# W_up's factors cast and subtracted whole instead of in two halves, in a hybrid decoder layer on one core

## The chip, the cores and the metric

One Trainium2 chip, one of its cores. The metric is the time of one launch on the device in microseconds (us), lower is better. A core has TensorE (PE, matmuls; PEld is its weight load), VectorE (DVE), ScalarE (ACT), GpSimd (POOL) and SyncE (SP, which here only issues DMAs), each with an instruction queue of its own, ordered among themselves by semaphores.

## The reference

One layer of a decoder: forgetting attention, then an MLP, on 512 prompt tokens and 8 x 4 sample tokens (544 together), all in float32. The part that matters here is the MLP:

```python
def sq_relu_mlp(x, g, w_up, w_down):
    h = rms_norm(x, g) @ w_up
    return jnp.square(jax.nn.relu(h)) @ w_down
# D_MODEL = 2048, D_FF = 8192, T = 544 tokens
# hp = hp + sq_relu_mlp(hp, mlp_norm[i], w_up[i], w_down[i]), the same for hs
```

## The kernel before, in words

Everything runs transposed: features lie on the partitions, the 544 tokens along the free axis. Every float32 product is three matmuls: each operand is split into a high part in a reduced format (fp32r, made by a cast on ACT) and a low part (the difference, made by a subtraction on VectorE), and high x low, high x high and low x high are added up in PSUM. For a weight the high part goes to `w_hi` and the rest to `w_lo`.

The kernel goes through the QKV projection, the attention, the output projection (W_o), W_up and W_down. Outside W_up a weight unit is 8 blocks of 128 x 128 (1024 elements a partition): SP loads it into one of four slots of `w_raw`, ACT casts it whole (`split`, L763), VectorE subtracts it whole (L1141), into one of the two places of `w_hi` and `w_lo`, and TensorE does 48 matmuls with it (L1686, L1687, L1690).

**W_up** is done by a Strassen-like scheme (seven products in place of eight). Two row blocks of 128 hidden features, two halves of the 2048 inputs and two halves of the 544 tokens (272) make a *quad*; there are NQ = 32. A quad has four blocks of W_up, A11, A12, A21, A22, each 128 x 1024 in `w_raw`, and seven products, in the order P1, P2, P5, P4, P6, P3, P7 (named 0 to 6 in that order). The W operand of a product is its *factor*: A11 for P1, A12 for P2, A22 for P4, and sums for the others, made by VectorE: sum1 = A21 + A22 for P5, sum2 = A11 - sum1 for P6, sum4 = A12 + sum2 for P3, all three in the same buffer `s_sum`, and sum3 = A21 - A11 in `s_diff` for P7 (L1519, L1523, L1532, L1528). As sum2 and sum4 overwrite `s_sum`, they wait until the subtraction of the factor before has been made (sum2 for P5's, sum4 for P6's, sum1 of the next quad for P3's).

Each factor is again cast on ACT (`cast`, L990) and subtracted on VectorE (`rest`, L1508), here **in two halves** of 512 elements. `w_hi` and `w_lo`, two places of 1024 elements, are a ring of four half places. The half numbered n of 14 in quad q is cast once TensorE has used the half four before it (`act.wait_ge(a_used, QH * q + n - 3)`), and TensorE (`product`, L1955) waits for each half of 12 matmuls (L1965, L1967, L1968) for `a_lo`. The token operands (b11, t1, b21, t2, b22, n4, t3, each with a high and a low part) are made once, in and around quad 0; t3's low part is made by GpSimd (L752).

The sequence on each engine is written out by hand. In a steady quad q ACT does: the casts of P1, the square of C11 of quad q-1 (L1004), the first half of P2, the copy of P7's result of quad q-1 out of PSUM (`take_x`, L1000), second half of P2, P5, first half of P4, the copy of P1's result, second half of P4, P6 (then the copy of P5's result), P3, first half of P7, the copy of P6's result, second half of P7, three squares. VectorE does: P1's subtractions, sum1, P2's, three adds (C12, C22, C21 of quad q-1, L1542), P5's, half of P4's, sum2, the other half, sum3, P6's, the add of C11, sum4, three relus (L1548), P3's, P7's, one relu. The squares lie in `t_buf`, and SP stores them to `u_rows` in DRAM (L563); an add into `t_buf` waits until the store of the quad before has landed. In quad 1 VectorE also has the reciprocal of the RMS norm (L1609), between P2's and P5's subtractions.

SP issues, in each quad, the store of C11, then the four loads of the next quad's blocks (L558): A11 and A21 wait for sum3, A22 for P4's subtraction, A12 for sum4; then three stores. After quad 31 the W_down stage begins, with whole units.

Of the kernel before, what the change touches and what calls it, by code (L numbers as in the profile page):

```python
# [9 lines left out]
ALU = mybir.AluOpType  # L10
# [6 lines left out]
def fox_layer(nc, x_prompt, x_sample, cache_k, cache_v, cache_logf, page_table, attn_norm, w_qkv, q_norm,  # L17
# [33 lines left out]
    with ExitStack() as ctx:  # L51
# [304 lines left out]
        P1, P2, P5, P4, P6, P3, P7 = range(7)  # L356
        QH = 14
        A21, A22, A11, A12 = range(4)
        C11, C12, C22, C21 = range(4)
        X, Z, Y, W = range(4)  # L360

        def w_half(w, r):
            return w[:, r // 2, (r % 2) * 4:(r % 2) * 4 + 4]

        def factor(n):

            src = {P1: w_raw[:, A11], P2: w_raw[:, A12], P4: w_raw[:, A22], P7: s_diff}.get(n // 2, s_sum)
            return src[:, (n % 2) * 4:(n % 2) * 4 + 4, :]

# [30 lines left out]
        def _(sp):  # L400
# [148 lines left out]
            def load_factor(q, a):  # L549

                if q == 0:
                    sp.wait_ge(w_lo_made, U_D - 4 + (a - 2) % 4 + 1)
                elif a == A22:
                    sp.wait_ge(a_lo, QH * (q - 1) + 2 * P4 + 2)
# [22 lines left out]
            def load_down(j, m):  # L577
                u = U_D + KC * j + m
                if u < U_D + 4:
                    if u % 4 == A22:  # L580
                        sp.wait_ge(a_lo, QH * (NQ - 1) + 2 * P4 + 2)
# [175 lines left out]
        def _(act):  # L757
# [212 lines left out]
            def cast(q, n):  # L970

                if QH * q + n < 4:
                    act.wait_ge(unit_used, U_D - 1 + n // 2)
                else:
                    act.wait_ge(a_used, QH * q + n - 3)
                if n == 2 * P1:
                    act.wait_ge(quad_loaded[A11], 16 * (q + 1))
                elif n == 2 * P2:
                    act.wait_ge(quad_loaded[A12], 16 * (q + 1))
                elif n == 2 * P4:  # L980
                    act.wait_ge(quad_loaded[A22], 16 * (q + 1))
                elif n == 2 * P5:
                    act.wait_ge(a_sum, 4 * q + 1)
                elif n == 2 * P6:
                    act.wait_ge(a_sum, 4 * q + 2)
                elif n == 2 * P7:
                    act.wait_ge(a_sum, 4 * q + 3)
                elif n == 2 * P3:
                    act.wait_ge(a_sum, 4 * q + 4)
                nc.scalar.copy(w_half(w_hi, (QH * q + n) % 4), factor(n)).then_inc(a_hi, 1)  # L990

# [31 lines left out]


            cast(0, 0)
            cast(0, 1)
            after_even(7)
            cast(0, 2)
            cast(0, 3)
            after_odd(7)  # L1030
            cast(0, 4)
            t2_cast(7)
            n4_cast(7)
            cast(0, 5)
            cast(0, 6)
            take_x(0, 0)
            cast(0, 7)
            for p in range(4):
                b22_cast(p)
            cast(0, 8)  # L1040
            cast(0, 9)
            t3_cast(0)
            t3_cast(1)
            take_x(0, 1)
            cast(0, 10)
            cast(0, 11)
# [4 lines left out]
            cast(0, 12)  # L1051
            take_x(0, 2)
            cast(0, 13)
            act.wait_ge(ssq_ready, 2)
# [82 lines left out]
        def _(dve):  # L1137
# [372 lines left out]
            def rests(q, unit):  # L1510
                rest(q, 2 * unit)
                rest(q, 2 * unit + 1)

            def sum1(q):
                if q:
                    dve.wait_ge(a_lo, QH * (q - 1) + 2 * P3 + 2)
                dve.wait_ge(quad_loaded[A21], 16 * (q + 1))
                dve.wait_ge(quad_loaded[A22], 16 * (q + 1))
                nc.vector.tensor_tensor(s_sum[:], w_raw[:, A21], w_raw[:, A22], ALU.add).then_inc(a_sum, 1)  # L1519

            def sum2(q):
                dve.wait_ge(a_lo, QH * q + 2 * P5 + 2)
                nc.vector.tensor_tensor(s_sum[:], w_raw[:, A11], s_sum[:], ALU.subtract).then_inc(a_sum, 1)  # L1523

            def sum3(q):
                if q:
                    dve.wait_ge(a_lo, QH * q)
# [47 lines left out]


            rests(0, P1)
            after_even(7)
            o_add(KC - 1)
            rests(0, P2)  # L1580
            b21_rest(7)
            sum1(0)
            t2_rest(7)
            n4_sum(7)
            rests(0, P5)
            n4_rest(7)
            rests(0, P4)
            sum2(0)
            t3_diff(0)
            t3_diff(1)  # L1590
            rests(0, P6)
            for p in range(4):
# [3 lines left out]
            for p in range(2, 5):  # L1596
                t3_diff(p)
            rests(0, P3)
            for p in range(5, UC):
# [3 lines left out]
            add(0, C11)  # L1603
            rests(0, P7)
            rests(1, P1)
            sum1(1)
            rests(1, P2)
            dve.wait_ge(std_ready, 2)
# [52 lines left out]
        def _(pe):  # L1661
# [293 lines left out]
            def product(i, k, n, bank, hi, lo, start, made=None):  # L1955

                for h in range(2):
                    pe.wait_ge(a_lo, 2 * QH * i + (QH * k + 2 * n + h + 1))
                    r = (QH * k + 2 * n + h) % 4
                    wh, wl = w_half(w_hi, r), w_half(w_lo, r)  # L1960
                    out = quad_bank(k, bank)
                    for c in range(4 * h, 4 * h + 4):
                        if made is not None:
                            pe.wait_ge(made, c + 1)
                        pe.matmul(out, wh[:, c % 4], lo[:, c], start=start and c == 0, stop=False,  # L1965
                                  skip_group_check=not start)
                        pe.matmul(out, wh[:, c % 4], hi[:, c], start=False, stop=False, skip_group_check=not start)  # L1967
                        ins = pe.matmul(out, wl[:, c % 4], hi[:, c], start=False, stop=c == UC - 1,  # L1968
                                        skip_group_check=not start)
                    ins.then_inc(a_used, 1)  # L1970

# [101 lines left out]
```

## Time and profile before

| | us |
|---|---|
| median of 3 runs (lowest, highest) | 2260.63 (2255.12, 2263.93) |
| the profiled execution | 2260.23 |
| its span, first to last instruction | 2258.6 |
| TensorE busy | 2186.7 |
| VectorE busy | 1233.0 |
| ACT busy | 836.6 |
| W_up, first to last matmul of it | about 770 to 1461 |

The profile is of one execution. Times in its rows count from the span's start. A row of the groups gives line, engine, operation, destination<-sources, shapes and count; a row in order of time gives start, duration, engine, line, operation, and in brackets the idle time before it and what ended it. Matmuls overlap, so a matmul lasts 0.29 us and the next starts 0.13 later; on ACT and VectorE too an operation's listed end lies some 0.1 us after the next one's start. Idle time of an engine that is not the bottleneck costs nothing by itself.

### The profile page before, as it was taken

To read this page: it belongs to the slowest core of one execution; us is meant where nothing else is said; L and a number is where in the kernel's file an instruction comes from. 1 tells how busy PE (TensorE), PEld (TensorE's weight loads), DVE (VectorE), ACT (ScalarE), POOL (GpSimd) and SP (SyncE) were. 2 spreads that over 40 slices of the span, in tenths; PEclk is the share of its full clock that TensorE was granted. 3 is DMA by queue.
4 is the path that set the end of the run, shared out by engine and by line. 5 is a ranking of instruction groups with operands and counts; after the bars stand their busy time and mean duration, and the time that the engine had idled before them with its cause. 6 is when DMAs were issued, how large, how long until landed. Compare 5 with 4: busy or idle time off the path is not lost.

```text
span 2258.6 us, 42813 instructions
## 1 busy us (share of the span) xinstructions
PE 2186.7 (97%) x17481; PEld 2131.8 (94%) x17481; DVE 1233.0 (55%) x1905; ACT 836.6 (37%) x1495; POOL 205.1 (9%) x241
## 2 busy tenths in 40 slices
PE   6999998998899999999999999999999999999998
PEld 5999996676899999999999999999999999999998
DVE  5456666555433787777777777733333343333331
ACT  4233333555322455555555555512212221221212
POOL 5310002443101310000000000000000000000000
PEclk9999999999999999999999999999999999999999
DMA  4333225872333154454454454544333333334223
GB/s 129 92 87 92 84 80 177 266 237 78 94 86 91 48 134 114 122 141 114 121 141 113 122 141 113 163 141 131 94 115 111 104 114 102 123 94 122 84 85 97
DMA packets 420200, 265.45 MB, mean 118 GB/s; under 512 B 19376, under 2 KB 389552, under 8 KB 420096
## 3 DMA queue, kind: packets, MB, share of 16 engines
q1 hardware_dynamic: 417760, 263.06, 40.1%
q0 software_dynamic: 2336, 1.05, 0.3%
q8 instruction: 59, 0.97, 0.2%
q14 instruction: 45, 0.37, 0.0%
HBM read 238.96 MB, written 25.10 MB: 117 GB/s over the span
## 4 chain that ended last, share of the span: by engine, by line
PE 89%; DVE 4%; ACT 2%; SPq 2%; issue 1%; POOL 1%; DMA 1%; POOLq 0%; ACTq 0%; DVEq 0%
PE ps L1686 18%; PE ps L1687 18%; PE ps L1690 18%; PE ps L1965 10%; PE ps L1968 9%; PE ps L1967 9%; PE ps L1810 1%; PE ps L1834 1%; POOL tmp_c L686 1%; PE ps L1881 1%; PE ps L1863 1%; PE ps L1821 1%; PE ps L1848 1%; ACT sprob L878 0%; SPq L425 0%
## 5 line engine op out<-in xcount | busy, mean ns | idle before, releaser
L1141 DVE TENSOR_TENSOR w_lo<-w_raw,w_hi 128x1024 fp32r<-128x1024 f32 x210 | 258.4, 1230 | 691.6 <-ACT w_hi L763 691.3
L1686 PE MATMUL ps<-u_lo,w_hi 128*128 128x272 f32 x2048 | 556.3, 289 | 3.1 <-DVE w_lo L1141 3.1
L1687 PE MATMUL ps<-u_hi,w_hi 128*128 128x272 f32 x2048 | 553.9, 288 | 0.0
L763 ACT CAST w_hi<-w_raw 128x1024 fp32r<-128x1024 f32 x210 | 219.9, 1047 | 869.4 <-PE ps L1690 865.6
L1690 PE MATMUL ps<-u_hi,w_lo 128*128 128x272 f32 x2048 | 425.6, 289 | 0.0
L1686 PEld LDWEIGHTS ps<-u_lo,w_hi 128*128 128x128 f32 x2048 | 386.9, 189 | 3.4 <-issue 3.3
L1687 PEld LDWEIGHTS ps<-u_hi,w_hi 128*128 128x128 f32 x2048 | 385.2, 188 | 0.0
L1686 PE MATMUL ps<-act_lo,w_hi 128*128 128x272 f32 x1312 | 359.8, 291 | 10.6 <-DVE w_lo L1141 8.5
L1687 PE MATMUL ps<-act_hi,w_hi 128*128 128x272 f32 x1312 | 357.0, 290 | 0.0
L1690 PEld LDWEIGHTS ps<-u_hi,w_lo 128*128 128x128 f32 x2048 | 320.2, 188 | 0.0
L1690 PE MATMUL ps<-act_hi,w_lo 128*128 128x272 f32 x1312 | 274.2, 290 | 0.0
L1686 PEld LDWEIGHTS ps<-act_lo,w_hi 128*128 128x128 f32 x1312 | 250.1, 191 | 11.5 <-issue 7.8
L1687 PEld LDWEIGHTS ps<-act_hi,w_hi 128*128 128x128 f32 x1312 | 249.2, 190 | 0.0
L1965 PE MATMUL ps<-b_lo,w_hi 128*128 128x272 f32 x768 | 223.8, 291 | 3.8 <-issue 3.5
L1965 PE MATMUL ps<-t_lo,w_hi 128*128 128x272 f32 x768 | 223.0, 290 | 4.3 <-issue 2.3
L1968 PE MATMUL ps<-b_hi,w_lo 128*128 128x272 f32 x768 | 223.4, 291 | 0.0
L1968 PE MATMUL ps<-t_hi,w_lo 128*128 128x272 f32 x768 | 222.2, 289 | 0.0
L1967 PE MATMUL ps<-b_hi,w_hi 128*128 128x272 f32 x768 | 222.2, 289 | 0.0
L1967 PE MATMUL ps<-t_hi,w_hi 128*128 128x272 f32 x768 | 221.2, 288 | 0.0
L1690 PEld LDWEIGHTS ps<-act_hi,w_lo 128*128 128x128 f32 x1312 | 206.9, 190 | 0.0
L990 ACT CAST w_hi<-s_sum 128x512 fp32r<-128x512 f32 x192 | 116.1, 621 | 176.7 <-PE ps L1968 103.6
L1508 DVE TENSOR_TENSOR w_lo<-w_raw,w_hi 128x512 fp32r<-128x512 f32 x192 | 132.8, 694 | 82.9 <-ACT w_hi L990 82.8
(226 smaller groups left out, 3398.6 us busy)
## 6 DMA issues: line engine op xcount, KB each, us to landing
w_raw<-in_w_up SPq DMA_DIRECT2D x128, 512.0 KB, 5.9
w_raw<-in_w_down SPq DMA_DIRECT2D x128, 512.0 KB, 3.8
w_raw<-in_w_qkv SPq DMA_DIRECT2D x48, 512.0 KB, 3.7
u_rows<-t_buf SPq DMA_DIRECT2D x128, 136.0 KB, 2.3
u_raw<-u_rows SPq DMA_DIRECT2D x32, 544.0 KB, 4.7
w_raw<-in_w_o SPq DMA_DIRECT2D x32, 512.0 KB, 3.8
v_page<-in_cache_v SPq DMA_DIRECT2D x64, 256.0 KB, 5.0
k_low<-in_cache_k SPq DMA_DIRECT2D x32, 256.0 KB, 4.4
```

Source lines behind the costliest of these rows:

```text
L686: nc.gpsimd.tensor_tensor(tmp_c[:, 0, :], tmp_c[:, 0, :], tmp_b[:, c % 2, :], ALU.add).then_inc(sq_added, 1)
L763: nc.scalar.copy(w_hi[:, k % 2], w_raw[:, k % 4]).then_inc(w_hi_made, 1)
L990: nc.scalar.copy(w_half(w_hi, (QH * q + n) % 4), factor(n)).then_inc(a_hi, 1)
L1141: nc.vector.tensor_tensor(w_lo[:, k % 2], w_raw[:, k % 4], w_hi[:, k % 2], ALU.subtract).then_inc(w_lo_made, 1)
L1508: nc.vector.tensor_tensor(w_half(w_lo, r), factor(n), w_half(w_hi, r), ALU.subtract).then_inc(a_lo, 1)
L1686: pe.matmul(out[:, a, :], wh, l[:, cols], start=start, stop=False)
L1687: pe.matmul(out[:, a, :], wh, h[:, cols], start=False, stop=False)
L1690: ins = pe.matmul(out[:, a, :], wl, h[:, cols], start=False, stop=stop)
L1810: pe.matmul(ps[:, SCORE_BANK + u % 2, 0:w], kq[:, NKV + n, t * P:w], kq[:, n // GRP, 0:w], start=True, stop=True).then_inc(score_done, 1)
L1965: pe.matmul(out, wh[:, c % 4], lo[:, c], start=start and c == 0, stop=False, skip_group_check=not start)
L1967: pe.matmul(out, wh[:, c % 4], hi[:, c], start=False, stop=False, skip_group_check=not start)
L1968: ins = pe.matmul(out, wl[:, c % 4], hi[:, c], start=False, stop=c == UC - 1, skip_group_check=not start)
```

## The change

The casts and subtractions of W_up's factors are made whole, 1024 elements each, as those of the other weights: 7 casts and 7 subtractions a quad in place of 14. The ring is of two whole places: unit n of a quad is cast once unit n-2 is used, and TensorE waits once for its whole factor. `a_hi` and `a_lo` count units (QU = 7); `a_used` still counts halves (QH = 14). Where a copy or a sum stood between the two halves of a factor, it now stands ahead of the whole (the copies of P7's and of P6's result, ahead of the casts of P2 and P7; sum2, ahead of P4's subtraction) or behind it (the copy of P1's result, now behind P5's cast and ahead of P4's). In quad 0 the operations between halves are placed in the same way.

```diff
-        QH = 14
+        QU, QH = 7, 14
...
-        def w_half(w, r):
-            return w[:, r // 2, (r % 2) * 4:(r % 2) * 4 + 4]
-
         def factor(n):
 
-            src = {P1: w_raw[:, A11], P2: w_raw[:, A12], P4: w_raw[:, A22], P7: s_diff}.get(n // 2, s_sum)
-            return src[:, (n % 2) * 4:(n % 2) * 4 + 4, :]
+            return {P1: w_raw[:, A11], P2: w_raw[:, A12], P4: w_raw[:, A22], P7: s_diff}.get(n, s_sum)
...
             def cast(q, n):
 
-                if QH * q + n < 4:
-                    act.wait_ge(unit_used, U_D - 1 + n // 2)
+                if QU * q + n < 2:
+                    act.wait_ge(unit_used, U_D - 1 + n)
                 else:
-                    act.wait_ge(a_used, QH * q + n - 3)
+                    act.wait_ge(a_used, QH * q + 2 * n - 2)
...
-                nc.scalar.copy(w_half(w_hi, (QH * q + n) % 4), factor(n)).then_inc(a_hi, 1)
+                nc.scalar.copy(w_hi[:, (QU * q + n) % 2], factor(n)[:]).then_inc(a_hi, 1)
...
             for q in range(1, NQ):
-                cast(q, 0)
-                cast(q, 1)
+                cast(q, P1)
                 if q > 1:
                     square_u(q - 1, C11)
-                cast(q, 2)
                 take_x(q - 1, 3)
-                for n in range(3, 7):
-                    cast(q, n)
+                cast(q, P2)
+                cast(q, P5)
                 take_x(q, 0)
-                for n in range(7, 10):
-                    cast(q, n)
+                cast(q, P4)
+                cast(q, P6)
                 if q == 1:
                     square_u(0, C11)
                 take_x(q, 1)
-                for n in range(10, 13):
-                    cast(q, n)
+                cast(q, P3)
                 take_x(q, 2)
-                cast(q, 13)
+                cast(q, P7)
                 for i in (C12, C22, C21):
                     square_u(q - 1, i)
...
             def rest(q, n):
-                dve.wait_ge(a_hi, QH * q + n + 1)
-                r = (QH * q + n) % 4
-                nc.vector.tensor_tensor(w_half(w_lo, r), factor(n), w_half(w_hi, r), ALU.subtract).then_inc(a_lo, 1)
+                dve.wait_ge(a_hi, QU * q + n + 1)
+                k = (QU * q + n) % 2
+                nc.vector.tensor_tensor(w_lo[:, k], factor(n)[:], w_hi[:, k], ALU.subtract).then_inc(a_lo, 1)
...
             def sum4(q):
-                dve.wait_ge(a_lo, QH * q + 2 * P6 + 2)
+                dve.wait_ge(a_lo, QU * q + P6 + 1)
...
             for q in range(1, NQ):
                 if q > 1:
-                    rests(q, P1)
+                    rest(q, P1)
                     sum1(q)
-                    rests(q, P2)
+                    rest(q, P2)
                 for i in (C12, C22, C21):
                     add(q - 1, i)
-                rests(q, P5)
-                rest(q, 2 * P4)
+                rest(q, P5)
                 sum2(q)
-                rest(q, 2 * P4 + 1)
+                rest(q, P4)
                 sum3(q)
-                rests(q, P6)
+                rest(q, P6)
                 add(q, C11)
                 sum4(q)
                 for i in (C12, C22, C21):
                     relu(q - 1, i)
-                rests(q, P3)
-                rests(q, P7)
+                rest(q, P3)
+                rest(q, P7)
                 relu(q, C11)
...
             def product(i, k, n, bank, hi, lo, start, made=None):
 
-                for h in range(2):
-                    pe.wait_ge(a_lo, 2 * QH * i + (QH * k + 2 * n + h + 1))
...
+                pe.wait_ge(a_lo, 2 * QU * i + (QU * k + n + 1))
+                r = (QU * k + n) % 2
+                out = quad_bank(k, bank)
+                for c in range(UC):
...
+                    if c % 4 == 3:
+                        ins.then_inc(a_used, 1)
```

The other waits on `a_lo` (sum1, sum2, sum3, the loads of A22) are rewritten in the same way and stand for the same events.

## Rows read from the trace of the kernel before

**Rows 1.** The page: busy time, the chain by engine, half subtractions (mean ns of one).

```profile
PE 2186.7 (97%) x17481; PEld 2131.8 (94%) x17481; DVE 1233.0 (55%) x1905; ACT 836.6 (37%) x1495; POOL 205.1 (9%) x241
...
PE 89%; DVE 4%; ACT 2%; SPq 2%; issue 1%; POOL 1%; DMA 1%; POOLq 0%; ACTq 0%; DVEq 0%
...
L1508 DVE TENSOR_TENSOR w_lo<-w_raw,w_hi 128x512 fp32r<-128x512 f32 x192 | 132.8, 694 | 82.9 <-ACT w_hi L990 82.8
```

**Rows 2.** A steady quad: length, busy PE, PEld, DVE, ACT, POOL, clock, DMA, GB/s.

```profile
1100.92:1122.11 21.19, 21.19 (x170) 21.19 (x169) 16.49 (x27) 10.93 (x22) 0.00 (x0) 1.00 0.47 126
```

**Rows 3.** Waits in 800 to 1463 us: who waited for whom, total, times, longest.

```profile
ACT w_hi L990 <- DVE s_sum L1532: 60.3, 30, 2.0
...
PE ps L1965 <- DVE w_lo L1508: 1.5, 2, 1.3
```

**Rows 4.** ACT in order of time: a whole cast, then parts of the steady quad.

```profile
746.02 1.05 ACT L763 CAST w_hi<-w_raw 128x1024 fp32r<-128x1024 f32 x1 [5.01 <-PE ps L1690]
...
1101.13 0.39 ACT L1000 COPY c_buf<-ps 128x272 f32<-128x272 f32 x1 [0.89 <-PE ps L1968]
1101.41 0.62 ACT L990 CAST w_hi<-w_raw 128x512 fp32r<-128x512 f32 x1
...
1110.21 0.62 ACT L990 CAST w_hi<-s_sum 128x512 fp32r<-128x512 f32 x1 [0.89 <-PE ps L1968]
...
1113.12 1.14 ACT L990 CAST w_hi<-s_sum 128x512 fp32r<-128x512 f32 x2 [2.01 <-DVE s_sum L1532]
```

**Rows 5.** VectorE in order of time: a whole subtraction, then the steady quad around sum4.

```profile
747.10 1.23 DVE L1141 TENSOR_TENSOR w_lo<-w_raw,w_hi 128x1024 fp32r<-128x1024 f32 x1 [4.83 <-ACT w_hi L763]
...
1111.47 0.43 DVE L1542 TENSOR_TENSOR t_buf<-ps,c_buf 128x272 f32<-128x272 f32 x1
1111.82 1.22 DVE L1532 TENSOR_TENSOR s_sum<-w_raw,s_sum 128x1024 f32<-128x1024 f32 x1
1112.95 1.14 DVE L1548 SCALAR_TENSOR_TENSOR t_buf<-t_buf,tmp_c 128x272 f32<-128x272 f32 x3
1114.01 1.28 DVE L1508 TENSOR_TENSOR w_lo<-s_sum,w_hi 128x512 fp32r<-128x512 f32 x2
```

**Rows 6.** TensorE in order of time: last matmul of P5, first of P4.

```profile
1109.88 0.29 PE L1968 MATMUL ps<-t_hi,w_lo 128*128 128x272 f32 x1
1110.01 0.29 PE L1965 MATMUL ps<-n_lo,w_hi 128*128 128x272 f32 x1
```

**Rows 7.** Quad 1 in order of time, all engines: its start, reciprocal, P5, store, P3.

```profile
802.29 0.28 PE L1965 MATMUL ps<-b_lo,w_hi 128*128 128x272 f32 x1
...
804.03 3.55 DVE L1609 RECIPROCAL tmp_c<-tmp_c 128x544 f32<-128x544 f32 x1
...
809.02 1.28 DVE L1508 TENSOR_TENSOR w_lo<-s_sum,w_hi 128x512 fp32r<-128x512 f32 x2
...
809.99 0.29 PE L1967 MATMUL ps<-t_hi,w_hi 128*128 128x272 f32 x1
...
813.61 0.43 ACT L1004 ACTIVATE t_buf<-t_buf 128x272 f32<-128x272 f32 x1
...
816.00 0.44 DVE L1542 TENSOR_TENSOR t_buf<-ps,c_buf 128x272 f32<-128x272 f32 x1 [1.01 <-DMA u_rows<-t_buf]
...
819.38 0.36 PE L1965 MATMUL ps<-b_lo,w_hi 128*128 128x272 f32 x1 [0.28 <-DVE w_lo L1508]
```

**Rows 8.** Quad 0 in order of time: TensorE's idle time before P5 and P3, GpSimd.

```profile
778.50 0.36 PE L1965 MATMUL ps<-t_lo,w_hi 128*128 128x272 f32 x1 [2.31 <-issue]
...
792.24 0.57 PE L1965 MATMUL ps<-b_lo,w_hi 128*128 128x272 f32 x1 [3.51 <-issue]
...
793.85 7.90 POOL L752 TENSOR_TENSOR t_lo<-t_raw,t_hi 128x272 fp32r<-128x272 f32 x6 [5.77 <-ACT t_hi L968]
```

**Rows 9.** The page: DMA issues of W_up's blocks, KB each, median us to landing.

```profile
w_raw<-in_w_up SPq DMA_DIRECT2D x128, 512.0 KB, 5.9
```

**Rows 10.** The stretch of P3 in quad 0, columns as in rows 2.

```profile
792.24:797.80 5.56, 5.56 (x24) 5.56 (x25) 5.56 (x11) 5.54 (x13) 3.95 (x3) 0.50 1.18 298
```

More of the change, by code:

```diff
@@ L553, in load_factor @@
                 elif a == A22:
-                    sp.wait_ge(a_lo, QH * (q - 1) + 2 * P4 + 2)
+                    sp.wait_ge(a_lo, QU * (q - 1) + P4 + 1)
                 else:
@@ L580, in load_down @@
                     if u % 4 == A22:
-                        sp.wait_ge(a_lo, QH * (NQ - 1) + 2 * P4 + 2)
+                        sp.wait_ge(a_lo, QU * (NQ - 1) + P4 + 1)
                     else:
@@ L970, in cast @@
             def cast(q, n):
-                if QH * q + n < 4:
-                    act.wait_ge(unit_used, U_D - 1 + n // 2)
-                else:
-                    act.wait_ge(a_used, QH * q + n - 3)
-                if n == 2 * P1:
+                if QU * q + n < 2:
+                    act.wait_ge(unit_used, U_D - 1 + n)
+                else:
+                    act.wait_ge(a_used, QH * q + 2 * n - 2)
+                if n == P1:
                     act.wait_ge(quad_loaded[A11], 16 * (q + 1))
-                elif n == 2 * P2:
+                elif n == P2:
                     act.wait_ge(quad_loaded[A12], 16 * (q + 1))
-                elif n == 2 * P4:
+                elif n == P4:
                     act.wait_ge(quad_loaded[A22], 16 * (q + 1))
-                elif n == 2 * P5:
+                elif n == P5:
                     act.wait_ge(a_sum, 4 * q + 1)
-                elif n == 2 * P6:
+                elif n == P6:
                     act.wait_ge(a_sum, 4 * q + 2)
-                elif n == 2 * P7:
+                elif n == P7:
                     act.wait_ge(a_sum, 4 * q + 3)
-                elif n == 2 * P3:
+                else:
                     act.wait_ge(a_sum, 4 * q + 4)
-                nc.scalar.copy(w_half(w_hi, (QH * q + n) % 4), factor(n)).then_inc(a_hi, 1)
+                nc.scalar.copy(w_hi[:, (QU * q + n) % 2], factor(n)[:]).then_inc(a_hi, 1)
             def take_x(q, j):
@@ L1022, in _ @@
             n4_cast(6)
-            cast(0, 0)
-            cast(0, 1)
+            cast(0, P1)
             after_even(7)
-            cast(0, 2)
-            cast(0, 3)
+            cast(0, P2)
             after_odd(7)
-            cast(0, 4)
+            cast(0, P5)
             t2_cast(7)
             n4_cast(7)
-            cast(0, 5)
-            cast(0, 6)
+            cast(0, P4)
             take_x(0, 0)
-            cast(0, 7)
             for p in range(4):
                 b22_cast(p)
-            cast(0, 8)
-            cast(0, 9)
+            cast(0, P6)
             t3_cast(0)
@@ L1044, in _ @@
             take_x(0, 1)
-            cast(0, 10)
-            cast(0, 11)
+            cast(0, P3)
             for p in range(4, UC):
@@ L1050, in _ @@
                 t3_cast(p)
-            cast(0, 12)
             take_x(0, 2)
-            cast(0, 13)
+            cast(0, P7)
             act.wait_ge(ssq_ready, 2)
@@ L1505, in rest @@
             def rest(q, n):
-                dve.wait_ge(a_hi, QH * q + n + 1)
-                r = (QH * q + n) % 4
-                nc.vector.tensor_tensor(w_half(w_lo, r), factor(n), w_half(w_hi, r), ALU.subtract).then_inc(a_lo, 1)
-            def rests(q, unit):
-                rest(q, 2 * unit)
-                rest(q, 2 * unit + 1)
+                dve.wait_ge(a_hi, QU * q + n + 1)
+                k = (QU * q + n) % 2
+                nc.vector.tensor_tensor(w_lo[:, k], factor(n)[:], w_hi[:, k], ALU.subtract).then_inc(a_lo, 1)
             def sum1(q):
                 if q:
-                    dve.wait_ge(a_lo, QH * (q - 1) + 2 * P3 + 2)
+                    dve.wait_ge(a_lo, QU * (q - 1) + P3 + 1)
                 dve.wait_ge(quad_loaded[A21], 16 * (q + 1))
@@ L1521, in sum2 @@
             def sum2(q):
-                dve.wait_ge(a_lo, QH * q + 2 * P5 + 2)
+                dve.wait_ge(a_lo, QU * q + P5 + 1)
                 nc.vector.tensor_tensor(s_sum[:], w_raw[:, A11], s_sum[:], ALU.subtract).then_inc(a_sum, 1)
@@ L1574, in _ @@
             n4_rest(6)
-            rests(0, P1)
+            rest(0, P1)
             after_even(7)
             o_add(KC - 1)
-            rests(0, P2)
+            rest(0, P2)
             b21_rest(7)
@@ L1584, in _ @@
             n4_sum(7)
-            rests(0, P5)
+            rest(0, P5)
             n4_rest(7)
-            rests(0, P4)
+            rest(0, P4)
             sum2(0)
@@ L1590, in _ @@
             t3_diff(1)
-            rests(0, P6)
+            rest(0, P6)
             for p in range(4):
@@ L1597, in _ @@
                 t3_diff(p)
-            rests(0, P3)
+            rest(0, P3)
             for p in range(5, UC):
@@ L1603, in _ @@
             add(0, C11)
-            rests(0, P7)
-            rests(1, P1)
+            rest(0, P7)
+            rest(1, P1)
             sum1(1)
-            rests(1, P2)
+            rest(1, P2)
             dve.wait_ge(std_ready, 2)
@@ L1955, in product @@
             def product(i, k, n, bank, hi, lo, start, made=None):
-                for h in range(2):
-                    pe.wait_ge(a_lo, 2 * QH * i + (QH * k + 2 * n + h + 1))
[L1959 to L1970, printed above, removed]
+                pe.wait_ge(a_lo, 2 * QU * i + (QU * k + n + 1))
+                r = (QU * k + n) % 2
+                out = quad_bank(k, bank)
+                for c in range(UC):
+                    if made is not None:
+                        pe.wait_ge(made, c + 1)
+                    pe.matmul(out, w_hi[:, r, c], lo[:, c], start=start and c == 0, stop=False,
+                              skip_group_check=not start)
+                    pe.matmul(out, w_hi[:, r, c], hi[:, c], start=False, stop=False, skip_group_check=not start)
+                    ins = pe.matmul(out, w_lo[:, r, c], hi[:, c], start=False, stop=c == UC - 1,
+                                    skip_group_check=not start)
+                    if c % 4 == 3:
+                        ins.then_inc(a_used, 1)
             def quad(i, k, first=False):
```

2 lines of the change are left out of this document (1 added, 1 removed).

## The prediction

> **What bounds the kernel now.** I read the page first: TensorE is busy 97% of the span and the chain that ended last is 89% TensorE, with VectorE at 4% and ACT at 2% [rows 1]. So the two engines that the change relieves do not set the time on the whole; the question is only whether they keep up in the stage that it touches. The table by stretch shows one steady quad, 21.19 us: TensorE is busy all of it, VectorE 16.49, ACT 10.93 [rows 2]. A quad is 7 units of 24 matmuls, so a unit is 21.19/7 = 3.03 us. The waits say the same from the other side: over some 30 quads TensorE waited for VectorE's W factors 1.5 us in all, while ACT waited 60.3 us, 2.0 in each quad, for the fourth sum, and nobody behind it was late for that [rows 3]. Each factor is ready well before its matmuls.
>
> **What it removes.** Per unit, two casts of 512 elements and two subtractions of 512 become one of each. Two half casts back to back take 1.14 us, a whole one 1.05 (the down stage has them); two half subtractions 1.28, a whole one 1.23 [rows 4, 5]. That takes about 0.1 us off ACT and 0.05 off VectorE per unit, some 20 and 10 us over 224 units, and all of it lies beside matmuls. TensorE has the same matmuls and one wait less per unit. Matmuls follow each other at 0.13 us across a boundary as within a unit [rows 6], so there is nothing in that wait to win. I cost this side at nothing; the cover is TensorE's own 21.19 us.
>
> **What it costs.** The ring keeps its bytes, but it is now two places instead of four. Before, half n could be cast once half n-4 was used: three halves, 4.5 us, to make one half. Now unit n is cast once unit n-2 is used, and it must be whole before unit n-1 ends: one unit, 3.03 us. So I walk the steady quad, time counted from the start of the unit before.
>
> Hand-overs: TensorE to ACT 0.20 (unit starts at 1110.01, cast at 1110.21), ACT to VectorE 0.03 (cast ends 747.07, subtraction starts 747.10), VectorE to ACT 0.08 (sum ends 1113.04, cast 1113.12). On one engine the next operation starts before the listed end of the last: 1.13 after a sum of 1.22 (1111.82 to 1112.95) and so 1.14 after a subtraction of 1.23, 0.35 after an add or a relu (three relus from 1112.95, the next at 1114.01), 0.28 after a copy of c_buf (1101.13 to 1101.41), 0.95 after a whole cast by the same 0.1 [rows 4 to 6]. TensorE resumes with a penalty: in quad 1 the half factor was ready at 809.71 (809.02 and a half's 0.69), and the second matmul came at 809.99, where its regular place is 0.13 after the unit's start; 809.99 - 809.71 - 0.13 = 0.15 [rows 1, 7]. So a factor ready later than 3.03 - 0.15 = 2.88 stalls TensorE.
>
> P1, P5, P4 and P6: 0.20 + 1.05 + 0.03 + 1.23 = 2.51, slack 0.37, if VectorE is free at 1.28. The sums queued between them end their slot at 1.28 + 1.14 + 1.14 = 3.56, which is 0.53 in the next unit, before 1.28. P2: ACT first copies c_buf for the quad before, released by the same event, 0.28 more: 2.79, slack 0.09. P7: the same copy, but P3's delay, below, gives it slack. The places between are filled by three adds (1.05) and three relus (1.05), which also end before the next subtraction.
>
> P3 is the one that fails. Its cast needs sum4, sum4 needs the subtraction of P6 (they share s_sum), and P6's cast now needs all of P5 used, which is P4's start. From there: cast of P6 ends 1.25; its subtraction starts 1.28; the add for C11 2.42; sum4 2.77 to 3.99; cast of P3 4.07 to 5.12; its subtraction 5.15 to 6.38; plus 0.15, 6.53. TensorE has 2 x 3.03 = 6.05 until then. **Stall 0.48 us in each steady quad.** Before, the same chain started half a unit earlier on both halves and had a half factor less to finish, with cast P3 at 1113.12, 3.11 after P4's start, where the walk now has 4.07. The chain starts afresh at every P4, so nothing is made up later. Quads 2 to 31: 30 x 0.48 = 14.4 us.
>
> Quad 1: VectorE does the reciprocal of rstd (3.55 us) between P2's subtraction and P5's. From the quad's start (802.29 before): subtraction of P2 at 1.56, reciprocal at 2.70, relu at 6.25, adds to 7.65, subtraction of P5 to 8.88, +0.15 = 9.03 against 6.05 due. P4 starts at 12.06, P6's cast at 12.26, followed on ACT by the square that the first store waits for: 12.26 + 0.95 + 0.43 = 13.64. Square's end to the add released by that store was 1.96 before (814.04 to 816.00): add at 15.60, sum4 15.95 to 17.17, P3's cast 17.25 to 18.30, its subtraction 18.33 to 19.56, +0.15 = 19.71 [rows 7]. Before, P3 started at 819.38 with 0.07 of restart in it, 17.16 after the quad's start. Difference 2.55, taken as 2.6 us.
>
> Quad 0: P5 waits for a whole cast and subtraction behind sum1 instead of a half, about 1.2 us later, but TensorE idles 3.5 us before P3 there, which takes it up. P3 itself starts about 1.1 later. P7 then ends when GpSimd has made t3_lo, 7.90 us of work from 793.85 [rows 8]; that work hangs on ACT casts behind P3's, some 0.3 us later. I take 0.3, between 0.1 and 1.5.
>
> Loads and stores: A11, A21 and A22 are issued about 0.7 us later and A12 about 1 us (they wait for sum3 and sum4); w_up lands 5.9 us after issue [rows 9], and each is wanted 8 us or more after it; the cover is 2 us, and without it the load would add its excess to every quad. The three stores follow the squares about 0.4 us later, and the adds that wait for them come half a quad after. The last quad to the down stage: VectorE and ACT finish P7 about as much later as TensorE does, so the idle time before the first down unit stays.
>
> Sum: 14.4 + 2.6 + 0.3 = 17.3 us. The profiled execution took 2260.23 (span 2258.6 and 1.6 around it), the median of the runs is 2260.63. So 2277.5 by the one, 2278 by the other.
>
> [...] In the steady quad VectorE is busy 78% and ACT 52% [rows 2]; neither is full. [...]
>
> **Rivals.** A, the chain fits: the six hand-overs or the overlap of operations turn out 0.1 us shorter each, and P3 is in time. For it: the margin is 0.48 in 6.53. Against it: each term has its row. Only quads 0 and 1 cost: 2263.5, within 0.5%. Chance 0.12. B, not slower: shorter work where TensorE already waits for W. Two halves against one whole save 0.09 + 0.05 = 0.14 us on each wait that the second half ends; there are five such places at most (quads 0 and 1), so 0.7 us less: 2260. It decides only if every chain of a whole unit ends before 2.88, or 5.90 over two units. Chance 0.04. C, P2 stalls too: its slack is 0.09, and a release 0.2 late, or a whole cast of 1.15, makes it 0.1 to 0.2 per quad, 3 to 6 us more: 2281 to 2284. Chance 0.14. [...] Chance 0.12. [...]
>
> **How the numbers follow.** The forecast has 0.58, the rivals 0.12, 0.04, 0.14 and 0.12. Low end: the chain 0.2 shorter, 30 x 0.28 + 2.9 = 11.3, 2272, reached down to 2270 for part of A. High end: C with D, 2286. About 0.5% (11.3 us) is what a measurement here can tell from no change: 2271.9 is the upper bound of "same". Faster 0.03; same 0.15; slower 0.82.
>
> **What would show it.** In the changed profile, a steady quad of 21.67 us with TensorE idle once, 0.3 to 0.5 us before L1965 of b22 (P3), put down to VectorE's w_lo; no idle before P2; sum4 starting 2.8 after P4's start; cast of P3 at 4.1; one idle of 3 us before P5 of quad 1. A quad still at 21.19 makes it wrong; so does idle in front of several units, or waits for w_raw's loads.

## The result, and the profile after

The changed kernel takes 2290.07 us in the median of 4 runs (2286.64 to 2291.47), the one before 2259.43 (4 runs, 2255.12 to 2263.93). The ratio is 1.0133, 95% interval 1.011 to 1.0157: 30.6 us slower where 17.3 were forecast. In a second set it was 2290.85 against 2259.54, ratio 1.0142 [1.0127, 1.0157]. The direction was right; the time lies outside the range of 2270 to 2286.

The profiled execution took 2286.64 us, its span is 2285.0. The busy times and the chain by engine, from the page of the changed kernel, as [rows 1]:

```profile
span 2285.0 us, 42148 instructions
PE 2194.6 (96%) x17481; PEld 2130.7 (93%) x17481; DVE 1218.4 (53%) x1681; ACT 801.0 (35%) x1271; POOL 204.1 (9%) x241
...
PE 81%; DVE 8%; ACT 5%; issue 3%; SPq 1%; POOL 1%; DMA 1%; ACTq 0%; POOLq 0%; DVEq 0%
```

ACT lost 224 instructions and 36 us of work, VectorE 224 and 15 us, where 20 and 10 were forecast. None of it shortened the time. The chain now runs 8% through VectorE and 5% through ACT, where it was 4% and 2%. And 3% is "issue", time in which an engine waited for nothing that the profile shows, against 1%. That last number belongs to no step of the prediction.

One steady quad of the changed kernel, columns as in [rows 2]. Here and below P1 to P7 are the products of a quad:

```profile
1112.37:1134.03 21.66, 21.43 (x170) 21.22 (x169) 16.01 (x20) 9.78 (x15) 0.00 (x0) 1.00 0.46 123
```

21.66 us, where 21.19 stood before and 21.67 was forecast. The same quad in order of time, first TensorE (P4's first matmul, the end of P6, P3's start), then VectorE, then ACT:

```profile
1121.45 0.29 PE L1944 MATMUL ps<-n_lo,w_hi 128*128 128x272 f32 x1
...
1127.38 0.29 PE L1947 MATMUL ps<-t_hi,w_lo 128*128 128x272 f32 x1
1127.89 0.39 PE L1944 MATMUL ps<-b_lo,w_hi 128*128 128x272 f32 x1 [0.23 <-DVE w_lo L1494]
1128.12 0.29 PE L1946 MATMUL ps<-b_hi,w_hi 128*128 128x272 f32 x1
```

```profile
1122.73 1.23 DVE L1494 TENSOR_TENSOR w_lo<-s_sum,w_hi 128x1024 fp32r<-128x1024 f32 x1 [0.66 <-ACT w_hi L986]
1123.88 0.43 DVE L1524 TENSOR_TENSOR t_buf<-ps,c_buf 128x272 f32<-128x272 f32 x1
1124.23 1.22 DVE L1514 TENSOR_TENSOR s_sum<-w_raw,s_sum 128x1024 f32<-128x1024 f32 x1
1125.36 1.14 DVE L1530 SCALAR_TENSOR_TENSOR t_buf<-t_buf,tmp_c 128x272 f32<-128x272 f32 x3
1126.61 1.23 DVE L1494 TENSOR_TENSOR w_lo<-s_sum,w_hi 128x1024 fp32r<-128x1024 f32 x1
```

```profile
1121.65 1.05 ACT L986 CAST w_hi<-s_sum 128x1024 fp32r<-128x1024 f32 x1 [1.98 <-PE ps L1947]
...
1125.53 1.05 ACT L986 CAST w_hi<-s_sum 128x1024 fp32r<-128x1024 f32 x1 [2.54 <-DVE s_sum L1514]
```

From P4's start at 1121.45: cast of P6 0.20 (walk 0.20), its subtraction 1.28 (1.28), add 2.43 (2.42), sum4 2.78 (2.77), cast of P3 4.08 (4.07), its subtraction 5.16 (5.15) to 6.39 (6.38). Compare with [rows 4] and [rows 5], where P3's first cast came 3.11 after P4's start. In the rows of this kernel L986 is the cast, L1494 the subtraction, L1514 sum4, L1524 the add and L1530 the relus. Note how the loss reads on TensorE: the row says 0.23 us idle, yet from 1127.38 to 1127.89 there are 0.51 where 0.13 is regular, and the next matmul follows after 0.23, 0.10 more than regular. That makes 0.48. Over the stage the waits list only part of it, beside [rows 3] (waits of the changed kernel in 820 to 1484 us):

```profile
ACT w_hi L986 <- DVE s_sum L1514: 79.7, 31, 3.4
...
PE ps L1944 <- DVE w_lo L1494: 8.2, 31, 1.5
```

8.2 us in all, 31 times, once a quad, and 1.5 of it in quad 1, where the distance of the quads shows 13.9 lost in 29 steady ones (below). A short wait between pipelined matmuls is read from the distance of their starts, not from the idle time listed.

**Where 26.4 us of span went.** From the starts of VectorE's sum1 (one a quad) and of its adds in the W_down stage (one a unit), before and after: up to sum1 of quad 0, 774.66 and 774.04, -0.6; quads 0 and 1, to sum1 of quad 2, 49.28 and 56.06, +6.8; 29 steady quads, 614.41 and 628.34, +13.9; from sum1 of quad 31 to the first add of W_down, 35.87 and 35.60, -0.3; from the first add of W_down to the last, 773.96 and 780.55, +6.6; from there to the end, 10.46 and 10.45. About 1.0 of the 6.8 is no lost time: sum1 stands 9.68 us before its quad's P4 in the changed kernel, 10.64 before it in the old one, from quad 2 to quad 31. The stretch behind quad 31 gives this 0.96 back, and hides the 0.48 of quad 31's own P3. So counted on TensorE the 30 steady quads cost 14.4 us and quads 0 and 1 some 5.2, the 0.6 ahead of quad 0 taken off. The steady quads are as forecast. Two items are not: quads 0 and 1, and W_down, which the change does not touch.

In W_down the units of the changed kernel follow each other at 6.03 us and those of the kernel before at 6.05 to 6.06, 3.3 us less over the stage; but one unit takes 15.97 us. It is the first of block 4, where TensorE's loop over pairs of blocks begins its second pass. TensorE's rows with idle time in 1871 to 1880 us:

```profile
1875.44 0.59 PE L1667 MATMUL ps<-u_lo,w_hi 128*128 128x272 f32 x1 [4.04 <-issue]
...
1879.66 0.59 PE L1667 MATMUL ps<-u_lo,w_hi 128*128 128x272 f32 x1 [2.50 <-issue]
```

The W factor of that unit was there: its subtraction ended at 1867.78, TensorE had begun the unit at 1869.35, and both idle times lie inside it. The cause is "issue". The branch at the end of the loop's first pass, which is TensorE's own instruction, shows the same; its durations in ns (least, median, most of the two) in the changed kernel and in the one before:

```profile
L2014 PEldq COMPARE_BRANCH  x2: 76/2904/5731, 1869.3 to 2072.1; - x2
```

```profile
L2034 PEldq COMPARE_BRANCH  x2: 76/142/208, 1851.2 to 2044.9; - x2
```

The branch back took 5.73 us in place of 0.21. The two idle times make 6.5 of the unit's 9.9 us. Most of the other 3.4 are the clock: after the idle time 24 matmuls followed each other at 0.23 us and not 0.13, at a granted clock of 0.50 (third column from the end):

```profile
1879.66:1884.50 4.84, 4.84 (x21) 4.84 (x22) 0.00 (x0) 0.00 (x0) 0.00 (x0) 0.50 0.00 0
```

The queues of the DMA view in 1872 to 2060 us, that is the second pass, name what was missing; the columns are packets, MB, share of 16 engines:

```profile
q1 hardware_dynamic: 31933, 18.70, 33.1%
q8 instruction: 9, 0.15, 0.3%
```

Nine fetches of instructions, some 16 KB each. In the second pass of the kernel before (1852 to 2040 us) queue q8 moved nothing.

The account of this execution: 14.4 for the steady quads, 5.2 for quads 0 and 1, 9.9 for the unit in W_down, 3.3 back by W_down's faster pace, and 0.2 in the rest make the 26.4. The medians lie 30.6 apart, 4.2 more; the profiled execution is the fastest of its four, and no trace shows where the others lost the difference.

### The profile page after: what moved, and what is told of

Read it like the earlier page. It is cut to its first block, busy times and chain, and to the rows that moved or that the text cites. A ratio compares the mean times of both kernels' runs of the same rounds, so it can differ in the third digit from the quotient of the medians.

```text
span 2285.0 us, 42148 instructions
## 1 busy us (share of the span) xinstructions
PE 2194.6 (96%) x17481; PEld 2130.7 (93%) x17481; DVE 1218.4 (53%) x1681; ACT 801.0 (35%) x1271; POOL 204.1 (9%) x241
## 4 chain that ended last, share of the span: by engine, by line
PE 81%; DVE 8%; ACT 5%; issue 3%; SPq 1%; POOL 1%; DMA 1%; ACTq 0%; POOLq 0%; DVEq 0%
PE ps L1668 18%; PE ps L1667 18%; PE ps L1671 18%; PE ps L1944 7%; PE ps L1947 7%; PE ps L1946 7%; ACT w_hi L986 3%; DVE w_lo L1494 2%; DVE s_sum L1514 2%; PE ps L1791 1%; PE ps L1815 1%; POOL tmp_c L682 1%; PE ps L1862 1%; DVE t_buf L1524 1%; PE ps L1844 1%
## 5 line engine op out<-in xcount | busy, mean ns | idle before, releaser
L1127 DVE TENSOR_TENSOR w_lo<-w_raw,w_hi 128x1024 fp32r<-128x1024 f32 x210 | 258.4, 1231 | 697.8 <-ACT w_hi L759 697.5
L1667 PEld LDWEIGHTS ps<-u_lo,w_hi 128*128 128x128 f32 x2048 | 387.3, 189 | 10.4 <-issue 10.3
L986 ACT CAST w_hi<-s_sum 128x1024 fp32r<-128x1024 f32 x96 | 100.9, 1051 | 208.9 <-PE ps L1947 120.8
L1494 DVE TENSOR_TENSOR w_lo<-w_raw,w_hi 128x1024 fp32r<-128x1024 f32 x96 | 118.2, 1231 | 97.9 <-ACT w_hi L986 97.8
```

Of the source, the lines that this page charges most:

```text
L986: nc.scalar.copy(w_hi[:, (QU * q + n) % 2], factor(n)[:]).then_inc(a_hi, 1)
L1127: nc.vector.tensor_tensor(w_lo[:, k % 2], w_raw[:, k % 4], w_hi[:, k % 2], ALU.subtract).then_inc(w_lo_made, 1)
L1494: nc.vector.tensor_tensor(w_lo[:, k], factor(n)[:], w_hi[:, k], ALU.subtract).then_inc(a_lo, 1)
L1667: pe.matmul(out[:, a, :], wh, l[:, cols], start=start, stop=False)
```

## The experiments

All ratios are with runs of the kernel before on the same chip. The experiments ran on more than one chip, so times of different groups are compared by these ratios, not as they stand.

### The code of the W_down loop

**The changed kernel again**, unaltered.

> The changed kernel unaltered, for comparison with the others of this group. It measured 30.6 us over the kernel before (ratio 1.0133). Its steady quad was 21.66 us against 21.19, which gives 14.4 us over 30 quads; quads 0 and 1 gave about 5 us; and TensorE once stood idle for some 10 us where the W_down stage's outer loop begins its second pass (the last add of block 3 to the first of block 4 took 15.97 us, before 6.05). Both theories expect ratio 1.011 to 1.016. Theory K (code): the idle time at that loop is in every profile of this kernel. Theory R (chance): it is not, and the time then is 10 us lower.

Measured: 2290.85 us, ratio 1.0142 [1.0127, 1.0157]. The first unit of block 4 took 15.3 us again, and the branch back 5.63. It is not chance: the profiles of the three further variants of the changed kernel in which the head was not placed have it too, with 15.6 to 16.3 us.

**The changed kernel, the loop's head placed.** A directive on TensorE, ahead of the outer loop of W_down, asks for the next instruction, the loop's head, at the place `offset` of a block of 256 instructions (that the fetches go by 256 shows in their starts, below):

```diff
+            pe.addr_align(256, offset=0, max_nops=0)
             with pe.Fori(1, NBLK // 2 - 1) as j:
```

> The changed kernel with one directive ahead of TensorE's outer loop of the W_down stage, which puts the loop's first instruction at the start of a 256-instruction block. Theory K: the loop's body then spans 7 blocks of code instead of 8, nothing has to be fetched in its second pass, the 15.97 us at the first unit of block 4 become about 6, and the time is 10 us under that of the changed kernel (about 2280, ratio 1.009). Theory R (a semaphore or a load that the profile does not show): position of the code is indifferent, ratio as the changed kernel, 1.013.

Measured: 2278.89 us, ratio 1.0086 [1.0071, 1.010], 12.0 us under the changed kernel by the medians. All units at the block boundaries take 6.05 us, the branch back 0.21, and no instruction is fetched in the second pass. W_up is as in the changed kernel (quad 21.67).

**The kernel before, the head placed badly**: the same line with `offset=230`.

> The kernel before with the same directive, but for place 230 of a block, so that the loop's body spans 8 blocks. Theory K: it gains the idle time that the changed kernel has, 10 us more (about 2269.5, ratio 1.0044), and its casts are the old ones. Theory R: ratio 1.000.

Measured: 2267.84 us, ratio 1.0038 [1.0025, 1.0051], 8.3 us more; the first unit of block 4 took 14.72 us, the branch back 5.37. So the kernel before gets the idle time without any change to its casts.

**The limit**: `offset=190` and `offset=212` in the kernel before, one execution each.

> The kernel before with the outer loop of TensorE's W_down stage at place 190 of a block. The loop's body is 768 matmuls, each with its weight load, and 52 other instructions, 1588 in all; 190 + 1588 = 1778 are within 7 blocks of 256 (1792). Theory K with a limit at 7 blocks: no idle time at the second pass, the block lasts 96.4 to 96.9 us, no instruction fetch in it, time as before. Rival (only a start near 0 is good, or place is chance): 105 us for that block, 8 to 10 us more.

Measured: 2261.29 us; the block at the second pass lasts 96.85 us, like its neighbours, and q8 moves nothing in that pass (1852 to 2035 us).

> The same with place 212: 212 + 1588 = 1800, over 1792, so 8 blocks. Theory K: the block at the second pass lasts 105 to 107 us, with fetches through the whole second pass, 8 to 10 us more than before. Rival: as in the run with place 190.

Measured: 2262.38 us; that block lasts 102.40 us where the three before it take 96.43, 6.0 us more, and TensorE's row in it and the queues of the second pass (1849 to 2040 us) read

```profile
1853.43 0.39 PE L1686 MATMUL ps<-u_lo,w_hi 128*128 128x272 f32 x1 [3.96 <-issue]
```

```profile
q1 hardware_dynamic: 33435, 20.20, 34.9%
q8 instruction: 9, 0.15, 0.3%
```

One execution each does not settle the total time; the block and the fetches are clear. The 6.0 us are less than the 8 to 10 expected: here there was one long idle time and one of 0.23, not two long ones, and 12 matmuls at 0.23 us, where the changed kernel had 24. The loop's body has 1588 instructions: the trace of the kernel before has 3160 in the second pass, of which 4 x 393 are repeats of the two inner loops. In these runs it came round without a fetch where it lies in 7 blocks of 256 (heads 0 and 190), and was fetched anew where it needs 8 (heads 212 and 230, nine fetches each).

### The steady quad

**sum4 first**, code placed as in the changed kernel:

```diff
                 rest(q, P6)
-                add(q, C11)
                 sum4(q)
+                add(q, C11)
                 for i in (C12, C22, C21):
```

> The changed kernel with sum4 ahead of the add of C11 on VectorE. Theory of the chain: from P4's start to P3's the chain is 0.35 us shorter, 6.18 in place of 6.53, and the wait before P3 falls from 0.48 to 0.13 us per quad: quad 21.32, 30 x 0.35 = 10.5 us less than the changed kernel, about 2279.5, ratio 1.0088. Rival: the wait comes from ACT (the cast of P3 has copies and squares around it) or from the matmuls' own pace; then the quad stays at 21.66 and the time at 2290.

Measured: 2287.59 us, ratio 1.013 [1.0115, 1.0144]; the quad is 21.59 us, 0.07 under the changed kernel where 0.34 was expected. The expectation forgot two things, and VectorE's rows show both:

```profile
1122.92 1.23 DVE L1494 TENSOR_TENSOR w_lo<-s_sum,w_hi 128x1024 fp32r<-128x1024 f32 x1 [0.66 <-ACT w_hi L986]
1124.18 1.23 DVE L1514 TENSOR_TENSOR s_sum<-w_raw,s_sum 128x1024 f32<-128x1024 f32 x1
1125.32 0.43 DVE L1524 TENSOR_TENSOR t_buf<-ps,c_buf 128x272 f32<-128x272 f32 x1
1125.67 1.13 DVE L1530 SCALAR_TENSOR_TENSOR t_buf<-t_buf,tmp_c 128x272 f32<-128x272 f32 x3
1126.73 1.21 DVE L1494 TENSOR_TENSOR w_lo<-s_sum,w_hi 128x1024 fp32r<-128x1024 f32 x1
```

sum4 waits for the subtraction's end (1124.15), as it writes what that reads, so it starts 1.26 after the subtraction's start and not 1.14. And the add now stands behind it with the three relus, and holds VectorE until 1126.73, when the cast of P3 had ended at 1126.54. The chain moved from ACT's hand-over to VectorE's occupation.

**One relu ahead of sum4**, the cost made larger:

```diff
                 add(q, C11)
+                relu(q - 1, C12)
                 sum4(q)
-                for i in (C12, C22, C21):
+                for i in (C22, C21):
                     relu(q - 1, i)
```

> The changed kernel with one of the three relus (0.35 us) ahead of sum4 on VectorE. Theory of the chain: every 0.35 us put between the subtraction of P6 and sum4 shows in full: wait before P3 0.82 instead of 0.47 us, quad 22.01, 30 x 0.35 = 10.5 us more than the changed kernel, about 2301, ratio 1.0185. Rival (some of it is slack): less than 5 us more.

Measured: 2302.57 us, ratio 1.019 [1.0174, 1.0206], 45.5 us over the kernel before, where the changed kernel was 31.3 over it in its second set. The ratio expected was 1.0185, and the quad is 22.03 us (22.01 expected). No slack in that chain.

**The ring alone.** The kernel before, halves kept, with the wait of the changed ring:

```diff
-                    act.wait_ge(a_used, QH * q + n - 3)
+                    act.wait_ge(a_used, QH * q + n // 2 * 2 - 2)
```

> The kernel before with one wait changed: both halves of a factor are cast only once the whole unit two before is used, so the ring is that of the change and the operations are still halves. Theory H (the size of the operations costs): with halves, cast, subtraction and matmuls overlap; from P4's start the cast of P6 ends 1.34, sum4 3.62, the first half of P3's subtraction 5.27, under the 5.90 due; quad 21.19, ratio 1.000. Rival (the lost depth of the ring costs): quad near 21.66, 14 us more, ratio 1.006.

Measured: 2261.71 us against 2257.05 (ratio 1.0014, interval 1.0005 to 1.0023). A steady quad of it, and VectorE in it:

```profile
1120.00:1141.19 21.19, 21.19 (x170) 21.19 (x169) 16.40 (x26) 10.44 (x23) 0.00 (x0) 1.00 0.47 126
```

```profile
1135.98 1.29 DVE L1508 TENSOR_TENSOR w_lo<-s_sum,w_hi 128x512 fp32r<-128x512 f32 x2
1137.18 0.43 DVE L1542 TENSOR_TENSOR t_buf<-ps,c_buf 128x272 f32<-128x272 f32 x1
1137.53 1.21 DVE L1532 TENSOR_TENSOR s_sum<-w_raw,s_sum 128x1024 f32<-128x1024 f32 x1
1138.67 1.13 DVE L1548 SCALAR_TENSOR_TENSOR t_buf<-t_buf,tmp_c 128x272 f32<-128x272 f32 x3
1139.72 1.28 DVE L1508 TENSOR_TENSOR w_lo<-s_sum,w_hi 128x512 fp32r<-128x512 f32 x2
```

The quad is full again. The shallow ring costs nothing in the steady quad and some 3 us in all; quad 1 is 1.7 us longer (24.52 from sum1 to sum1, before 22.88). What costs 0.48 us a quad is that cast and subtraction are whole, in that ring: TensorE can no longer begin with the first half while the second is made.

**Both costs cut.** The changed kernel with `offset=0`, and

```diff
                 rest(q, P6)
-                add(q, C11)
                 sum4(q)
-                for i in (C12, C22, C21):
-                    relu(q - 1, i)
+                add(q, C11)
                 rest(q, P3)
+                for i in (C12, C22, C21):
+                    relu(q - 1, i)
                 rest(q, P7)
```

> The changed kernel with its two costs cut together: TensorE's outer loop of the W_down stage at the start of a block (12 us in the run before), and sum4 directly behind the subtraction of P6 with the three relus behind that of P3. sum4 waits for that subtraction's end, so it starts at 2.54 after P4's start; cast of P3 3.85 to 4.90, its subtraction 4.93 to 6.16, +0.15 = 6.31 against 6.05: wait 0.26 before P3, quad 21.45, 6.3 us less. Together about 2272.5, ratio 1.0058. Rival (VectorE's occupation sets P3): quad stays near the 21.59 of the run with sum4 first, 2276.5.

Measured: 2273.96 us, ratio 1.0074 [1.0062, 1.0087]; quad 21.45, to the hundredth as walked. VectorE's rows, the subtraction of P3 3.66 after that of P6 (1126.61 - 1122.73 = 3.88 in the changed kernel):

```profile
1121.02 1.23 DVE L1494 TENSOR_TENSOR w_lo<-s_sum,w_hi 128x1024 fp32r<-128x1024 f32 x1 [0.66 <-ACT w_hi L986]
1122.29 1.23 DVE L1514 TENSOR_TENSOR s_sum<-w_raw,s_sum 128x1024 f32<-128x1024 f32 x1
1123.43 0.43 DVE L1524 TENSOR_TENSOR t_buf<-ps,c_buf 128x272 f32<-128x272 f32 x1
1124.68 1.23 DVE L1494 TENSOR_TENSOR w_lo<-s_sum,w_hi 128x1024 fp32r<-128x1024 f32 x1 [0.82 <-ACT w_hi L986]
```

The ratio is 0.0016 over the 1.0058 expected, some 3.6 us, and the interval just excludes it. Even so cut, whole operations stay 0.26 us a quad behind halves.

### Quads 0 and 1

**The reciprocal in two halves**, in the changed kernel:

```diff
-            nc.vector.reciprocal(rstd, tmp_c[:, 0, :]).then_inc(rstd_ready, 1)
+            nc.vector.reciprocal(rstd[:, 0:HALF], tmp_c[:, 0, 0:HALF]).then_inc(rstd_ready, 1)
...
                 rest(q, P4)
+                if q == 1:
+                    nc.vector.reciprocal(rstd[:, HALF:T], tmp_c[:, 0, HALF:T]).then_inc(rstd_ready, 1)
+                    dve.wait_ge(rstd_ready, 3)
                 sum3(q)
```

> The changed kernel with the reciprocal of quad 1 in two halves of 272, the first where it stood, the second behind P4's subtraction. [...]

Measured: 2287.72 us, ratio 1.0129 [1.0114, 1.0144]. The estimate was 3 us less than the changed kernel, ratio 1.0125: the wait before P5 of quad 1 at 1.2 us in place of 2.9, and a clock that does not fall there; or only 1.8 us, if the fall came with the unit's place in the kernel and not with the wait. The changed kernel had 1.0133 and 1.0142, so the time of the runs does not tell 3 us from nothing; the profile tells what happened. TensorE idles 0.90 us before P5 in place of 2.75, and the unit runs at a granted clock of 1.00. Length of the stretch first, granted clock third from the end, this kernel and then the changed one:

```profile
813.08:816.10 3.02, 3.02 (x24) 3.02 (x25) 3.02 (x3) 0.18 (x1) 0.00 (x0) 1.00 0.00 0
```

```profile
812.25:816.88 4.63, 4.63 (x24) 4.63 (x25) 3.48 (x3) 0.00 (x0) 0.00 (x0) 0.63 0.00 0
```

24 matmuls in 3.02 us in the one, 4.63 in the other, with a granted clock of 0.63: 0.50 for 3.41 us of the stretch (812.75 to 816.16), 0.99 to 1.00 in the rest. The fall went with the wait. Quad 1 still lasts 27.59 us from sum1 to sum1 (28.39 in the changed kernel): its P6 now waits 0.33 us and its P3 still 0.81, where it was 1.47.

**A version to beat both**: the kernel before with the same edit and `offset=0`.

> The kernel before (halves, four half places) with the reciprocal of quad 1 in two halves, the second behind P4's subtractions, and the outer loop at the start of a block. TensorE waited 1.27 us before P5 and 0.28 before P3 of quad 1; both go, and with the 0.1 to 0.2 of restart some 1.9 us: ratio 0.9992, inside what a measurement can tell; the profile should show quad 1 at 21.3 us from sum1 to sum1 in place of 22.9. Rival: the second half of the reciprocal makes P6 or P3 late instead and nothing is won.

Measured: 2258.05 us against 2257.96, ratio 0.9998 [0.9988, 1.0007]: no difference. Quad 1 fell from 22.88 to 21.96 us and not to 21.3: TensorE still waited 0.16 before P6 and 0.49 before P3, so the rival came half true. Nothing here beats the kernel before by more than a measurement tells.

## Why the prediction failed, point by point

- **What bounds the kernel**: right. TensorE was full in a steady quad, and the removed work bought nothing.
- **The steady quad, 0.48 us before P3, nothing before P2**: right in place, cause and size (quads 21.66 to 21.67). The enlarged cost (22.03), the shortened chain (21.45) and the halves in the same ring (21.19) each came out within 0.02 us. The first shortening did not: sum4 first gave 21.59 where 21.32 was expected. With the halves undone, the wait before P3 came, 0.23 us as listed and 0.48 between the starts.
- **Rivals A, B and C** are excluded by the same numbers. Nor is it the ring of two places by itself: with halves it costs nothing in a steady quad.
- **Quads 0 and 1, 2.9 us, in the profile 5.2** (6.8 from sum1 to sum1, less the shift of 1.0 and the 0.6 won ahead of quad 0). For quad 1 the walk from the first matmul of the quad (803.29) had sum4 at 15.95; it came at 820.82, 17.53 later. The 1.6 between is the slow clock in P5: 4.63 us for its 24 matmuls, 3.02 with the reciprocal split. This is the D of the forecast's high end, given 0.12 and priced at 2.5 us, the 5.56 of [rows 10] less 3.03. No run shows 2.5 in that unit; this profile shows 1.6. The fall came again in the second profile of the changed kernel and in the one with the head placed (listed idle time 2.75 and 2.76 us), and the split reciprocal took it away; with sum4 first it did not come, after 2.61 us. The chance was too low: [rows 8] and [rows 10] had one fall at 3.5 us and none at 2.3, and 3.0 lies between. Quad 0 was mis-sized: quad 1 began 1.0 us later than before (803.29 against 802.29), where 0.3 was taken. P7 did not wait for GpSimd's t3_lo. It started only at 800.19, when its whole factor came, and that was late because four operations of VectorE ahead of it (b22's low part, L1480) took 3.79 us, where they had taken 1.73. GpSimd was at work beside them both times: before, they took 0.49 each while GpSimd's first operation took 2.41; now they took 1.0 each, and GpSimd's 0.96. What decides between the two is not shown. These two quads also vary from profile to profile of the changed kernel, 56.1 and 57.5 us, and 58.4 with the head placed.
- **The step that failed** is "TensorE has the same matmuls and one wait less per unit ... I cost this side at nothing". The removed waits are instructions of TensorE, and the traces have their rows. In the loop over quads, 15 passes of two quads, each took a register instruction: 405 rows ALU_OP at the line of `product` before (L1958), 195 in the changed kernel (L1938), 27 and 13 a pass, 14 fewer (697 instructions a pass where there were 711). In quad 0 each took a semaphore instruction: 14 rows EVENT_SEMAPHORE at the line of the wait before (L1964), 7 now (L1943). The pages agree: of the 665 instructions fewer (42813 and 42148) ACT and VectorE have 224 each, and the other 217 are 15 x 14 + 7. So the code behind them has 14 + 7 = 21 instructions fewer ahead of it. In the loop of W_down, a stage the walk never entered, the second pass then had nine instruction fetches where it had none before: 9.9 us in the profile, 12.0 by the medians of the run with the head placed. That run, ratio 1.0086, lies some 19 us over the kernel before, and 2278.89 is inside the range of 2270 to 2286: without this term the forecast's range would have held.

No trace states where a head lies in its block, but the starts of the fetches in the loop's first pass tell it. Where the head was placed they begin near multiples of 256. With the head at 0 they begin 253, 524, 758, 1046, 1269 and 1528 instructions behind it; with the head at 230, 275, 532, 1050, 1315 and 1556 behind it, which are the places 505, 762, 1280, 1545 and 1786. (Two are left out, one right behind the head and one right behind the inner loop; single ones stray by up to 28 places.) In the kernel before they begin 257, 528, 761, 1052, 1271 and 1526 behind the head, so its natural place is near 0. In the changed kernel they begin 266, 533, 789, 1043, 1320 and 1547 behind it, and near multiples of 256 these are only with the head near 235. That is 21 places back from 0, as counted above, and a body of 1588 fits into 7 blocks only up to 204. The places are an estimate from the traces; count, fetches and the four placed heads agree.

In these runs the body in 7 blocks came round without a fetch, with a branch back of 0.21 us at head 0, and the body in 8 had nine fetches of 16 KB, with a branch back of 5.37 at head 230. The limit lies between 7 and 8 blocks here; what sets it is not shown.

## What to carry to other kernels

Two whole places hide a chain of cast, subtraction and sum only while the whole chain between two releases fits (here 6.53 us as walked, where 6.05 were due): walk it from the event that frees the place, and look at the operation that stands between two uses of a shared buffer, here sum4. Halving the operations can be worth more than deepening the ring: here it was worth 0.48 us a quad, and the deeper ring nothing in a steady quad. And when an edit adds or removes instructions on an engine, waits included, compare the later loops of that engine for idle time with the cause "issue", a long branch back (here 5.73 us in place of 0.21) and instruction fetches (nine in place of none), before a difference is laid to the edit; where a long loop's body is near the limit, here between 7 and 8 blocks, place its head.

## What was not expected of the hardware

- A loop body of 1588 TensorE instructions, cheap at heads 0 and 190 of a block, cost 6.0 us once at head 212 and 8.7 at head 230, and 9.3 to 10.3 in the five profiles of the changed kernel and its variants whose head was not placed. A part of it is the granted clock, 0.50 behind the idle time: 24 matmuls at 0.23 us in the changed kernel, 12 at head 212.
- W_down's blocks run at one of two paces, 96.43 or 96.85 us, the same for either kernel. In the profiles with heads 230 and 212, and in the one with a relu ahead of sum4, the pace changed in the middle, at the fetch; in four others with the fetch it did not. It is worth 3.3 us over the stage, a part of what separates runs of one kernel. What sets it stays open.
- The granted clock fell to 0.50 after listed idle times of 1.1 to 3.6 us in quads 0 and 1, but not always at the same ones: behind 3.59 us before P5 of quad 0 it stood at 0.50 for 2.96 us of the unit in the first profile of the changed kernel, and at 1.00 for the whole unit, 24 matmuls in 3.05 us, in the second. An idle time of 2.31 us in the same place left it at 1.00 in the kernel before (24 matmuls in 3.03), and was followed by 3.42 us at 0.50 in the kernel with the ring alone. The shortest with a fall right behind it was 1.12 us (P7 of quad 0, head placed: 0.50 from 802.27, the unit's start at 802.04), the longest under 3 without one 2.98 (P3 of quad 0, a relu ahead of sum4: 1.00 for its 24 matmuls). The length of one idle time does not decide it here.
